# Two attention heads, two memory value projections and the gated output heads are issued in a new order in a one-layer hybrid trunk

**Trace summary.** The page is one execution under the profiler, slowest core; times in us unless marked ns, Lnnn a source line. Parts: engine busy times, 40 slices in busy tenths (PEclk is TensorE's granted clock), DMA queues, the critical chain, the costliest instruction groups (busy, mean ns, idle before and its releaser), DMA issues.

```text
span 1573.2 us, 23537 instructions
## 1 busy us (share of the span) xinstructions
PE 1521.1 (97%) x7943; PEld 1317.2 (84%) x7943; DVE 1173.8 (75%) x2127; ACT 681.3 (43%) x1216; POOL 378.7 (24%) x324
## 2 busy tenths in 40 slices
PE   7999988898899999999999999999999999999998
PEld 3866754556899999999999999988888888888887
DVE  3523455259899889978998886578778878788886
ACT  3134444212345773477635774344333333333331
POOL 4543010000612321122202224234222222232210
PEclk9899998998999999999999999999999999999999
DMA  6111030402877898769977899999999999999993
GB/s 227 56 54 54 0 134 1 160 1 107 285 230 244 306 355 301 232 237 354 341 264 239 304 330 393 364 338 349 364 334 340 355 317 353 335 370 368 345 359 147
DMA packets 170290, 403.01 MB, mean 256 GB/s; under 512 B 14192, under 2 KB 96112, under 8 KB 168176
## 3 DMA queue, kind: packets, MB, share of 16 engines
q1 hardware_dynamic: 133360, 268.01, 47.5%
q0 software_dynamic: 36864, 134.23, 24.2%
HBM read 347.67 MB, written 54.53 MB: 256 GB/s over the span
## 4 chain that ended last, share of the span: by engine, by line
PE 89%; DVE 5%; DMA 2%; ACT 2%; issue 1%; POOL 1%; SPq 0%; DVEq 0%; ACTq 0%
PE psum L511 55%; PE psum L1021 33%; DMA uraw<-in_uT 1%; POOL urow L489 1%; DMA xT<-in_xT 1%; DMA urow<-in_u,eidx 1%; ACT pr L1184 0%; DVE nk L1470 0%; DVE x L1555 0%; DVE ulo L1671 0%; DVE urow L1677 0%; DVE sco L1736 0%; DVE nklo L1476 0%; DVE mstat L1590 0%; DVE state L1574 0%
## 5 line engine op out<-in xcount | busy, mean ns | idle before, releaser
L511 PE MATMUL psum<-hhi,uhi 128*128 128x384 f32 x1024 | 347.3, 339 | 2.8 <-ACT act_s L1327 2.8
L511 PE MATMUL psum<-hlo,uhi 128*128 128x384 f32 x1024 | 342.7, 335 | 0.0
L489 POOL DMA_INDIRECT urow<-in_u,eidx x128 | 155.7, 1217 | 608.6 <-DVE urow L1677 412.8
L1403 ACT ACTIVATE vhi<-vraw 128x1024 fp32r<-128x1024 f32 x128 | 135.9, 1062 | 330.7 <-PE psum L1021 330.7
L1021 PE MATMUL psum<-vhi,whi 128*128 128x512 f32 x768 | 236.5, 389 | 0.0
L1021 PE MATMUL psum<-vlo,whi 128*128 128x512 f32 x768 | 236.5, 389 | 0.0
L1021 PE MATMUL psum<-vhi,wlo 128*128 128x512 f32 x768 | 236.4, 389 | 0.0
L489 POOL DMA_INDIRECT urow<-in_v,eidx x120 | 135.8, 1132 | 369.0 <-DVE acc L1879 368.1
L1873 DVE TENSOR_TENSOR vlo<-vraw,vhi 128x1024 fp32r<-128x1024 f32 x128 | 156.7, 1225 | 75.7 <-ACT vhi L1403 73.3
L511 PE MATMUL psum<-hhi,ulo 128*128 128x384 f32 x1024 | 199.5, 336 | 4.9 <-DVE ulo L1671 4.9
L511 PEld LDWEIGHTS psum<-hhi,uhi 128*128 128x128 f32 x1024 | 192.8, 188 | 3.9 <-ACT uhi L1320 3.4
(11 more groups left out here) (283 smaller groups left out, 1921.6 us busy)
## 6 DMA issues: line engine op xcount, KB each, us to landing
uraw<-in_uT SPq DMA_DIRECT2D x128, 512.0 KB
vraw<-in_v SPq DMA_DIRECT2D x128, 512.0 KB
acts_scratch<-act_s SPq DMA_DIRECT2D x128, 192.0 KB
gates_scratch<-stage SPq DMA_DIRECT2D x12, 2048.0 KB
gring<-gates_scratch SPq DMA_DIRECT2D x32, 768.0 KB
aring<-acts_scratch SPq DMA_DIRECT2D x128, 192.0 KB
wring<-in_chunks SPq DMA_DIRECT2D x23, 512.0 KB, 4.5
wout<-in_wout SPq DMA_DIRECT2D x1, 4096.0 KB, 12.7
```

Source lines behind the costliest of these rows:

```text
L489: g.indirect_dma_start(urow[k], None, table, bass.IndirectOffsetOnAxis(eidx[:, n % HK:n % HK + 1], 0)).then_inc(row_in[k], 16)
L511: return nc.tensor.matmul(out, lhsT, rhs, start=start, stop=stop)
L1403: a_(vhi[:, k, :], vraw[:, k, :], ACT.Copy).then_inc(s["vhi_ready"], 1)
```

**Timings so far.**

- time before, median of 3 runs: 1573.02 us (1572.38 to 1574.44)
- time of the profiled execution: 1575.02 us
- its span in the profile: 1573.2 us
- TensorE matmul (PE) busy: 1521.1 us, 97%
- TensorE weight load (PEld) busy: 1317.2 us, 84%
- VectorE (DVE) busy: 1173.8 us, 75%
- ScalarE (ACT) busy: 681.3 us, 43%
- GpSimd (POOL) busy: 378.7 us, 24%
- chain that ended last: PE 89%, DVE 5%, DMA 2%, ACT 2%, issue 1%, POOL 1%

**Computes.**

```python
h = rmsnorm(x, norm1_g)                                   # x: (1, 512, 1024) float32
u_z, u_xbc, u_dt, q_sb, k_sb, v_sb, q_mem = split(h @ w_in)
y_ssd = ssd_mixer(u_z, u_xbc, u_dt, ...)                  # 6 heads, 4 chunks of 128 tokens, rmsnorm(y * silu(u_z))
y_sb = rmsnorm(stick_breaking_attention(q_sb, k_sb, v_sb), sb_out_g)     # 6 heads, width 64, 512 tokens
mk, mv = split(rmsnorm(mem, mem_norm_g) @ w_mem_kv)       # 256 memory tokens
y_mem = rmsnorm(memory_cross_attention(q_mem, mk, mv, ...), mem_out_g)   # 4 heads
x = x + concatenate([y_ssd, y_sb, y_mem]) @ w_out
h2 = rmsnorm(x, norm2_g)
x = x + peer_ffn(h2, ...)          # 128*128 experts, 8 heads, the 16 best experts of each head

# stick breaking, one head and query block:
log_beta, log_keep = log_sigmoid(z), where(strict, log_sigmoid(-z), 0)
suffix = cumsum(log_keep, reverse=True) - log_keep
w = where(strict, exp(log_beta + suffix), 0);  out = w @ v
```

**Modification.** It does seven things.

1. The suffix sums of heads 4 and 5 (`kept`) and the memory's value projections `mv0`, `mv1` leave the projections and become entries of `STEPS` (`K`, `mv`), with the work of ScalarE and VectorE that belongs to them; `values(2)` comes later in the list.
2. ScalarE's Exp and Ln of a head's logits are a function of their own (`logs`), apart from the copies out of PSUM (`front`). Head 4's come after the norms of the memory keys and queries, head 5's are the step `E`.
3. The state-space outputs `y0`, `y1`, `y2` are steps too: `y0` before the last memory step, the others behind it. ScalarE's Silu of the gates, with its two table loads, goes with `y0`.
4. `ssqym` is computed before `ssqy`.
5. The output projection takes its eight channel blocks in the order 3, 4, 5, 6, 7, 0, 1, 2. The first two projections issue blocks 3 to 5 (the stick-breaking heads) before they wait for the other two groups. They use banks 5 and 6 instead of 7 and 0, and the transposes of later tiles use 7 and 0.
6. The loads of `x` and `wq` wait for the jobs `ym1` and `y0` to `y2`, not for the normalised groups.
7. The transposed input `xT[:, 2:8]` is loaded in three DMAs of two blocks each, not in one.

The diff, cut:

```diff
@@ -114,9 +115,10 @@
 
-STEPS = [("ssd", 0, 0), ("mem", 0, 0), ("mem", 0, 1), ("sv", 2, 0), ("ssd", 0, 1), ("mem", 0, 2), ("sn", 0, 0), ("mem", 0, 3),
-         ("mem", 0, 4), ("se", 0, 0), ("ssd", 0, 2), ("mem", 1, 0), ("mem", 1, 1), ("ssd", 0, 3), ("mem", 1, 2),
-         ("mem", 1, 3), ("mem", 1, 4)]
+STEPS = [("ssd", 0, 0), ("E", 5, 0), ("mem", 0, 0), ("H", 4, 0), ("mv", 0, 0), ("mem", 0, 1), ("mv", 1, 0), ("K", 4, 0),
+         ("ssd", 0, 1), ("mem", 0, 2), ("K", 5, 0), ("mem", 0, 3), ("sv", 2, 0), ("ssd", 0, 2), ("mem", 0, 4), ("sn", 0, 0),
+         ("mem", 1, 0), ("se", 0, 0), ("ssd", 0, 3), ("mem", 1, 1), ("mem", 1, 2), ("mem", 1, 3), ("y", 0, 0), ("mem", 1, 4),
+         ("y", 1, 0), ("y", 2, 0)]
...
 
@@ -142,12 +144,12 @@
 
 PROJ = [("Z", 0), "v0", "v1", "v2", ("K", 0), "v3", ("K", 1), "z0", ("V", 0), ("Z", 1), "z1", "z2", "qm0", ("K", 2), "qm1",
-        ("K", 3), "ssqm", "mk0", ("V", 1), ("Z", 2), "mk1", "rowm", "mv0", "mv1", ("K", 4), "mkss0", "mkss1", "qmss", ("K", 5)]
+        ("K", 3), "ssqm", "mk0", ("V", 1), ("Z", 2), "mk1", "rowm", "mkss0", "mkss1", "qmss"]
 JOBS = (["xbc0", "xbc1", "ssqx", "xbc2", "rowx", "xbc3", "xbc4", "dt"] + [f"q{i}" for i in range(3)]
         + [f"k{i}" for i in range(3)]
         + [name for item in PROJ for name in (sb_jobs(*item) if isinstance(item, tuple) else [item])]
         + [name for kind, c, t in STEPS for name in step_jobs(kind, c, t)]
-        + ["y0", "y1", "y2", "ssqy", "ssqym"])
+        + ["ssqym", "ssqy"])
...
@@ -311,7 +313,8 @@
             sp.dma_start(par[:], par_d).then_inc(s["head_in"], 16)
             sp.dma_start(xT[:, 0:2, :], xT_d[:, 0:2, :]).then_inc(s["head_in"], 16)
             sp.dma_start(wring[:, 0, :, :], wch_d[0]).then_inc(w_in[0], 16)
-            sp.dma_start(xT[:, 2:8, :], xT_d[:, 2:8, :]).then_inc(s["xT_in1"], 16)
+            for c in range(2, DC, 2):
+                sp.dma_start(xT[:, c:c + 2, :], xT_d[:, c:c + 2, :]).then_inc(s[f"xT_in{c}"], 16)
...
@@ -330,7 +333,9 @@
             full(sp, f"sk{SB_H - 1}C")
             sp.dma_start(keysT[:], keys_d).then_inc(s["tables_in"], 16)
             sp.dma_start(g2row[:], g2row_d).then_inc(s["tables_in"], 16)
-            sp.wait_ge(s["ymix_ready"], 5)
+            full(sp, "ym1")
+            for i in range(SC):
+                full(sp, f"y{i}")
             sp.dma_start(x1[:, 0:1, :], x_d[0:P, :].rearrange("(t p) d -> p t d", p=P)).then_inc(s["x0_in"], 16)
             sp.dma_start(wq[:], wq_d.rearrange("(c p) n -> p c n", p=P)).then_inc(s["wq_in"], 16)
             sp.dma_start(x1[:, 1:NT, :], x_d[P:T, :].rearrange("(t p) d -> p t d", p=P)).then_inc(s["x_in"], 16)
@@ -706,13 +711,9 @@
             logits(2)
             mem_keys(1)
             to_rows("rowm", "ssqm", rmB, MT)
-            for t in range(MT):
-                tokens(f"mv{t}", t, CHUNK_OF["mv"], 2, memT)
-            kept(4)
             heads_squares(0)
             heads_squares(1)
             query_squares()
...
             def ssd(t):
@@ -758,6 +759,8 @@
                     done(last, f"st{t}")
 
             def memory(c, t):
+                if t == c == 0:
+                    pe.wait_ge(s["mem_scaled"], DC + 2)
...
                 if t == NT:
                     o = job(f"ym{c}")
+                    if c == 0:
+                        freed(pe, f"mv{MT - 1}")
...
             pe.wait_ge(s["silu_done"], CC)
-            pe.wait_ge(s["mem_scaled"], DC + 2)
-            freed(pe, f"mv{MT - 1}")
 
...
                 done(last, "sbss")
-            for kind, c, t in STEPS:
-                if kind == "ssd":
-                    ssd(t)
-                elif kind == "mem":
-                    memory(c, t)
-                elif kind == "sv":
-                    values(c)
-                elif kind == "sn":
-                    sum_heads()
-            pe.wait_ge(s["m_ready"], NT)
-            pe.wait_ge(s["cdec_ready"], NT - 1)
-            freed(pe, f"st{NT - 2}")
-            for i in range(SC):
+            def mixed(i):
+
+                if i == 0:
+                    pe.wait_ge(s["m_ready"], NT)
+                    pe.wait_ge(s["cdec_ready"], NT - 1)
+                    freed(pe, f"st{NT - 2}")
                 o = job(f"y{i}")
...
                 for t in range(NT):
@@ -816,36 +812,57 @@
                         r_ = slice(HD * (h // HPG), HD * (h // HPG + 1))
                         last = mm(o[a:a + HD, t * P:(t + 1) * P], state[r_, t, h % HPG, :], cdec[r_, t, h % HPG, :], False, True)
                 done(last, f"y{i}")
+            for kind, c, t in STEPS:
+                if kind == "ssd":
+                    ssd(t)
+                elif kind == "mem":
+                    memory(c, t)
+                elif kind == "K":
+                    kept(c)
+                elif kind == "mv":
+                    tokens(f"mv{c}", c, CHUNK_OF["mv"], 2, memT)
+                elif kind == "sv":
+                    values(c)
+                elif kind == "sn":
+                    sum_heads()
+                elif kind == "y":
+                    mixed(c)
+            o = job("ssqym")
+            for i in range(2):
+                pe.wait_ge(s["sqym_ready"], i + 1)
+                last = mm(o, ones[:], sq[:, i, :], i == 0, i == 1)
+            done(last, "ssqym")
             o = job("ssqy")
             for i in range(SC):
                 pe.wait_ge(s["sqy_ready"], i + 1)
                 last = mm(o, ones[:], cin[:, i, 0:T], i == 0, i == SC - 1)
             done(last, "ssqy")
 
...
-            for b in range(8):
-
+
+            def all_freed(b):
                 pe.wait_ge(job_free[b], len([n for n in range(len(JOBS)) if n % 8 == b]))
             def t0_bank(e):
 
...
-                return psum[:, 7 if e % 2 == 0 else 0, :]
-
-            def project(n):
+                return psum[:, T0_BANKS[e % 2], :]
+
+            order = (3, 4, 5, 6, 7, 0, 1, 2)
+
+            def project(n, channels_=order):
                 t, half = divmod(n, 2)
                 o = t0_bank(n) if n < 2 else psum[:, 1 + (n - 2) % 4, :]
                 if n >= 6:
                     pe.wait_ge(s["x1_ready"], n - 3)
-                for c in range(DC):
-                    last = mm(o, ymix[:, c, t * P:(t + 1) * P], wout[:, c, half * 512:(half + 1) * 512], c == 0, c == DC - 1)
-                last.then_inc(s["o_full"], 1)
+                for c in channels_:
+                    if n < 2 and c == 6:
+                        pe.wait_ge(s["ymem_ready"], 2)
+                    if n < 2 and c == 0:
+                        pe.wait_ge(s["ymix_ready"], SC)
+                    last = mm(o, ymix[:, c, t * P:(t + 1) * P], wout[:, c, half * 512:(half + 1) * 512],
+                              c == order[0], c == order[-1])
+                if channels_[-1] == order[-1]:
+                    last.then_inc(s["o_full"], 1)
...
                     last.then_inc(s["h2t_full"], 1)
             pe.wait_ge(s["wout_in"], 16)
-            pe.wait_ge(s["ymix_ready"], 5)
             pe.wait_ge(s["sbmix_ready"], SC)
-            project(0)
-            project(1)
+            all_freed(T0_BANKS[0])
+            project(0, order[:3])
+            all_freed(T0_BANKS[1])
+            project(1, order[:3])
+            project(0, order[3:])
+            project(1, order[3:])
+            for b in range(8):
+                if b not in T0_BANKS:
+                    all_freed(b)
             project(2)
             turn0(0)
...
@@ -1079,11 +1102,13 @@
                         o = bank(name)[:, 0:cols.stop - cols.start]
                         a_(zs[:, e, cols], o, ACT.Copy, scale=HD ** -0.5).then_inc(s["zs_ready"], 1)
                         free(a_(nk[:, e, cols], o, ACT.Abs, scale=HD ** -0.5), name)
-                for e in range(2):
-                    for p in SB_PART:
-                        freed(act, f"sz{2 * c + e}{p}")
-                    link(a_(nk[:, e, :], nk[:, e, :], ACT.Exp, scale=-1.0))
-                    a_(nk[:, e, :], nk[:, e, :], ACT.Ln, bias=1.0).then_inc(s["lk_ready"], 1)
+
+            def logs(h):
+
+                for p in SB_PART:
+                    freed(act, f"sz{h}{p}")
+                link(a_(nk[:, h % 2, :], nk[:, h % 2, :], ACT.Exp, scale=-1.0))
+                a_(nk[:, h % 2, :], nk[:, h % 2, :], ACT.Ln, bias=1.0).then_inc(s["lk_ready"], 1)
...
             front(1)
+            logs(2)
+            logs(3)
             upper_nk(2)
...
-            upper_nk(4)
             for i in range(2):
                 freed(act, f"mk{i}")
                 a_(mksq[:, i, :], mkT[:, i, :], ACT.Square).then_inc(s["heads_squared"], 1)
             full(act, "rowm")
             free(a_(rowr[:, 4:4 + MT], bank("rowm")[:, 0:MT], ACT.Copy), "rowm")
-            for t in range(MT):
+            for i in range(2):
+                full(act, f"mkss{i}")
+                link(a_(mksq[:, i, :], bank(f"mkss{i}")[:, 0:M], ACT.Ln, scale=1.0 / HD, bias=eps[:, 0:1]))
```

(147 more changed lines are left out.)

**Predicted.** TensorE was taken to wait on short VectorE and ScalarE chains in the changed stretch, and to limit the expert stage. Idle time 3.4 + 5, clock 2 and load about half a microsecond sum to 11 us less: 1562 us, range 1554 to 1570.

**After the run.** The kernel needs nearly the same time, 0.31% less.

The changed kernel takes 1567.03 us (median of 16 runs, 1564.43 to 1571.86); the kernel before, timed beside it, takes 1572.43 us (16 runs, 1565.97 to 1575.15). The ratio is 0.9969, 95% interval [0.9958, 0.9981]. That is 4.9 us less, where 11 us less were forecast. The ratios in this document are not quite the quotients of the two medians, which here are 5.4 us apart.

What follows compares the result with a forecast made beforehand.

Steps and rivals of the forecast that it cites:

- TensorE's idle time in the steps would be filled: In the 200 to 280 us stretch, moved independent TensorE work fills about 5 of the other 12 us idle.
- memory steps without a filler: Steps (1,1) to (1,3) now stand without a filler, a reason to count on only about 5 of 12 us.
- some 10 us more work for each of VectorE and ScalarE: In the same stretch both engines receive the moved heads' work, by estimate some 10 us each, limiting the idle time filled.
- a busier TensorE keeps its clock: At the output projection, whose slice stands at 0.83, a busier TensorE should keep its clock, worth 2 us.
- the wait before the output projection would go: Its 3.36 us wait for the last normalised group should go entirely, as six early matmuls let the last norms finish.
- the split input load is worth half a microsecond: Splitting the input load is worth perhaps half a microsecond.
- the gain would pass through the expert stage undiminished: The expert stage, limited by TensorE, should start earlier by the 11 us and keep its length.
- The other side: Memory and state-space chains lengthen beyond the fillers' cover, clock stays low: near 1577 us; chance 0.07 for slower by over 0.2%.

**Why the gain came out at less than half of the forecast.**

**The main cause.** The whole gain comes from the new end of the mixer. The moved steps, counted as 5 us less, made their own stretch 5.0 us longer and took part of that gain away. So the change has two parts that act against each other. The new order at the end of the mixer (memory squares first, and two output projections that start on the stick-breaking blocks before the other groups are normalised) alone makes the kernel 8.3 us faster (ratio 0.9947 [0.9934, 0.9961], put into the kernel before by itself). The moved steps alone give nothing (1.0007 [0.9997, 1.0016]). Together they are at 0.9969 [0.9958, 0.9981], so beside the new end the moved steps cost about 3 us. The intervals of the end alone and of the whole just touch, and by medians (6.5 and 5.4 us below the kernel before) the cost is 1 us, so its size is uncertain. The traces are clearer. The stretch from the memory's norms to the first sum of squares holds the same work in both orders; it took 83.46 us before (83.50 us with the new end alone) and 88.46 us after (88.99 us with the moved steps alone). The forecast counted 5.4 us for the end, where the trace shows 7.1 us, and 5 us less for the steps, where it shows 5.0 us more.

**That TensorE's idle time in the steps would be filled: this step failed.** The prediction read 12 us of idle time in the steps and counted on 5 us of it, from independent work moved in between. (Its four slices end at 280 us and hold only 1.8 of the 3.36 us of the wait ahead of the projection, so they leave 13.4 us; the waits of the steps by themselves add up to 12.5 us.) TensorE's waits there fell by 1.2 us only, from 12.5 to 11.3 us, and those for the normalised memory weights rose from 5.4 to 8.2 us. The prediction had named one reason, memory steps without a filler, and given it too small a price: some waits were filled, but others ran together into two of 3.37 and 3.44 us. Its other reason, some 10 us more work for each of VectorE and ScalarE, did not come: from 200 to 280 us they were busy for 42.4 and 37.2 us, where it had been 44.5 and 40.0 us. What changed is the order in VectorE's queue. At both long waits the weights' exponentials were done 8.5 and 6.7 us before VectorE began to normalise them, with the work of a state-space chunk ahead in its queue. With the last state-space chunk put back to its old place between memory steps the second of these became 1.39 and 2.84 us and the time stayed at 0.9965 [0.9952, 0.9979], so a swap of one pair does not cure it. An idle sum over slices says how much is missing, not that work put anywhere in the stretch fills it.

**That a busier TensorE keeps its clock: right at the projection, wrong in the steps.** The prediction gave 2 us for the clock and looked for them in the projection alone. There it was 3.0 us: the way from the projection's start to the queries went from 25.45 to 22.42 us. In the steps the granted clock went the other way, from a mean of 0.90 to 0.82 between 188 and 272 us, though TensorE was busy for 72.09 us and not 70.92. At the low level (1.2 GHz) the memory heads' output takes 3.68 us, at full clock 1.94 us. This term was missing in the sum, and it is larger than the idle time that the moved work filled: the steps' stretch grew by 5.0 us while its waits shrank by about 1 us, so its matmuls took some 6 us more. The run that shows it added work: seven useless matmuls, 6.6 us of TensorE time, ahead of three waits for the memory weights (3.37, 3.44 and 1.35 us) brought the changed kernel from 0.9969 to 0.9914 [0.9900, 0.9927]; the clock from 254 to 270 us was 1.00 and not 0.51, and the steps took 81.90 us. The same seven at places without a wait gave 1.0016 [1.0005, 1.0027], 7.4 us slower than the changed kernel. So the low clock behind these waits comes from the waits, and keeping it away is worth more in this stretch than the idle time filled by moved steps. But the low clock seems not to be the whole of the 5.0 us. With the old order of the steps, the new end and useless matmuls in its waits the ratio was 0.9926 [0.9913, 0.9939], much the same, and its steps took 78.48 us, 3.4 us less than the new order with its waits filled (mean clocks of 0.98 and 0.96). And a low clock that falls into time in which TensorE would have waited can cost nothing: with the new end alone the steps ran at 0.86 and not 0.90 and took the same 83.5 us. How the 5.0 us divide between the clock and the longer chains stays open, and the new order of the steps has no clear worth even at full clock. Which of the moved pieces (the suffix sums, the value projections, the outputs with the Silu ahead of the last memory step) did most of the harm was not tried. The Trainium skill says in "TensorE: Matmul & The Clock Gate", section "Part 1: The HAM clock gate (the "warmup" mystery)", that "the default state is throttled, and activity releases the throttle". By that rule useless work in a wait may shorten a kernel, and the same seven matmuls agree: 8.6 us less in the waits, 7.4 us more elsewhere.

**That the wait before the output projection would go: right.** It was 3.36 us and is 0. With the steps moved and the old end, it was back at 3.46 us.

**That the split input load is worth half a microsecond: not settled.** The first eviction came 0.22 us earlier in this pair of traces. Over all traces it came at 33.10 to 34.57 us with one load (three traces) and at 32.88 to 33.94 us with three (five traces), 0.6 us earlier on average, and the spread is larger than the difference.

**That the gain would pass through the expert stage undiminished: right as far as the traces can tell.** The span fell by 6.2 us, of which 5.8 us were there at the transposes of the third tile (369.01 us before, 363.21 us after). From there to the end the eight traces take 1201.5 to 1206.5 us, so a loss or gain of 2 us in this stage would not be seen: with the new end alone the kernel was 7.4 us ahead at that point and 5.1 us at its end.

**The other side.** The prediction put the slower outcome at serial chains that grow by more than the fillers cover while the clock stays low. The steps did grow, by 5.0 us, though VectorE and ScalarE got no more work in them, and their clock was not as low as before but lower. They did not carry the kernel with them because the end gave 7.1 us.

**What to carry to other kernels.**

When work is moved to fill TensorE's waits, list the waits one by one with their releasers, and ask of each what it becomes; a sum of idle time over a stretch hides that several short waits may turn into one long one. Look at the granted clock of the stretch as well, since here a busier TensorE at a lower clock took 5 us more for the same work. When a change has parts at two places, time each part alone: one half of this one gave at least as much as the whole, and the other nothing. Before a difference between two traces is given to a change, look how much the same stretch differs between other traces of the same code.

**What the runs showed of the hardware.**

- Useless matmuls in TensorE's waits made the kernel 8.6 us faster, 0.55% of its time, and the same matmuls elsewhere made it 7.4 us slower.
- The clock also fell where the records show TensorE without idle time. In the changed kernel it was 0.62 from 192 to 196 us, with TensorE busy for all of these 4 us, and part of what it did before was narrow: 16 records of 2 columns, and 4 of 6 columns just ahead of the twelve matmuls below. In the four other traces of the new order these 4 us stand at 0.65 to 0.72. In the traces of the kernel before and of the changed kernel the clock also falls at about 52 us, in the midst of 64 records of 6 columns that run back to back (10.86 us before, 9.72 us after). What about these stretches brings the clock down was not tried.

```profile
189.19 1.84 PE L516 MATMUL psum<-halves,qsq 128*128 128x2 f32 x16
...
192.88 2.83 PE L516 MATMUL psum<-upto,sega 128*128 128x128 f32 x12
...
211.00 1.58 PE L516 MATMUL psum<-upto,sega 128*128 128x128 f32 x12
```

The same twelve matmuls took 2.83 us in the low stretch and 1.58 us one chunk later.

- A lower clock in a stretch with waits need not make it longer: the same steps took 83.46 us at a mean clock of 0.90, with 13.1 us idle, and 83.50 us at 0.86, with 10.3 us idle.
